# A mixer with separate weight slots per kind of slab, deferred copies, paired backward steps, and the last head's outputs issued among the output projection

### Which function is being tuned?

```python
c_act = silu(c)
sh1, sc1, g1, sh2, sc2, g2 = split(c_act @ w_ada + b_ada, 6)
h = rmsnorm(x, norm1_g) * (1 + sc1) + sh1
proj = h @ w_in                        # 5120 columns: [pool | q | k | v | g], 1024 each
pooled = window_mean(u_pool) - u_pool  # windows 2/4/8/16, four groups of 256 channels
pool_out = (pooled @ pool_w) * pool_scale
qh, kh = rotary(q) * dh**-0.5, rotary(k)          # 4 heads of 256
ret = retention_fwd(qh, kh, v) + retention_bwd(qh, kh, v)   # chunks of 128, 16 per head,
                                       # a state of 256 x 256 carried in either direction
ret = ret * rsqrt(mean(ret * ret) + EPS)
ret_out = silu(g) * ret
x = x + g1 * (concat([pool_out, ret_out]) @ w_out)
h2 = rmsnorm(x, norm2_g) * (1 + sc2) + sh2
x = x + g2 * ((silu(h2 @ w_gate) * (h2 @ w_up)) @ w_down)   # d_ff 5632
out = rmsnorm(x, final_g)
```

### What was edited?

Memory is laid out by hand: each buffer has a fixed offset, and two buffers that share bytes order each other. In the mixer the slabs of `w_in` have a ring of three slots of their own and those of `w_ada` a ring of two; `w_in` loads are issued ahead of the phase that uses them, and the rotary tables one pair ahead. Some operations at the end of a step (the bf16 copy of the state; the reciprocal and the scaled copy of the outputs) are put on a list and issued at the start of the next step. The backward chain goes in pairs of chunks: one transpose group and one copy for two. It runs beside the q groups, the outputs of a head run beside its g groups and the next head's k and v groups. The last head's output steps are issued between the groups of the output projection, which reads them from on-chip memory in place of DRAM; the barrier is gone, five of the `w_out` slabs are cast by their own load, and three go through DRAM as before. The normed rows of the first row tiles go to DRAM (`h2d`) and come back; the first gate and up pass takes the token tiles in the order 0, 2, 3, 1, and `h2T` has another layout, in which the 512 columns of a matmul are four runs of 128.

```diff
+    win_order = [("p", 3), ("p", 2), ("p", 1), ("p", 0)]
+    for h in range(NH):
+        win_order += [("k", h), ("v", h), ("q", h), ("g", h)]
+    win_base = {"p": 0, "q": 1024, "k": 2048, "v": 3072, "g": 4096}
+    ring_in = Ring([sW[0], sA[0], sW[1]])
+    ring_ada = Ring([sW[2], sA[1]])
+    slabs_in = {}
+    win_n = [0]
+
+    def prefetch_in(upto):
+        while win_n[0] < min(upto, len(win_order)):
+            key = win_order[win_n[0]]
+            flat, B_ = ring_in.load(w_in[(win_base[key[0]] + key[1] * 256) // 256])
+            slabs_in[key] = (v256(flat), B_)
+            if 2 <= win_n[0] < 2 + NWS:
+                precast_out(win_n[0] - 2)
+            win_n[0] += 1
+
+    prefetch_in(1)
+    for g_ in (3, 2, 1, 0):
+        sc.dma("pool", d_pw[g_], pw[:, g_], pool_w[g_].rearrange("(cc p) d -> p cc d", p=128), writes=[B_pw[g_]])
+    prefetch_in(3)
...
+    def cs_load():
+        i = csc[0]
+        csc[0] += 1
+        if i < 8 * NH:
+            sc.dma("sp", d_cs[i % 2], csb[i % 2].rearrange("p a b -> p (a b)"), cs[i % 4], writes=[B_cs[i % 2]])
...
+            cs_load()
...
+    deferred = []
+
+    def flush():
+        while deferred:
+            deferred.pop(0)()
...
+    def k_tr(h, ns_, dirn):
+        s_ = h % 2
+        col = h if dirn == "f" else 4 + h
+        kT = kvT[s_][0]
+        j = (ns_[0] // 2) % 2
+        w = 256 * len(ns_)
+        base = 256 * (ns_[0] % 2) if len(ns_) == 1 else 0
...
-        sc.op("pe", fn, reads=[Bk[n // 4], B_small], writes=[PB[7]])
-        sc.op("act", lambda e: e.activation(out=kdt[j], in_=PTb[7][:, 0:256], func=AF.Copy, scale=kd[:, col:col + 1]),
+        sc.op("pe", fn, reads=[B_kt[s_][ns_[0] // 4], B_k[s_], B_small], writes=[PB[7]])
+        dst = kdt2[j].rearrange("p a b -> p (a b)")[:, base:base + w]
+        sc.op("act", lambda e: e.activation(out=dst, in_=PTb[7][:, base:base + w], func=AF.Copy, scale=kd[:, col:col + 1]),
               reads=[B_T], writes=[PB[7], B_kdt[j]])
-        return j
...
-            o, Bo = Sb_all[:, n - 1, :], B_Sb[n - 1]
-        sc.op("act", lambda e: e.activation(out=o, in_=st, func=AF.Copy), reads=[Bs], writes=[Bo])
+            o, wr = Sb_all[:, n - 1, :], [B_Sb[n - 1]] + ([B_SbR] if first else [])
+        deferred.append(lambda: sc.op("act", lambda e: e.activation(out=o, in_=new, func=AF.Copy), reads=[Bn_], writes=wr))
 
     def bchain(h):
         prev = None
-        for n in list(range(NCH - 1, 0, -1)) + [None]:
+        pairs = [(14, 15), (12, 13), (10, 11), (8, 9), (6, 7), (4, 5), (2, 3), (1,), None]
+        for pr in pairs:
             if prev is not None:
-                k_delta(h, prev[0], prev[1], "b", prev[0] == NCH - 1)
-            prev = None if n is None else (n, k_tr(h, n, 4 + h))
+                for q_, n in enumerate(sorted(prev, reverse=True)):
+                    k_delta(h, n, "b", n == NCH - 1, 6 - q_)
+            if pr is not None:
+                k_tr(h, pr, "b")
+                prev = pr
+            else:
+                k_tr(h, (0, 1), "f")
             yield
 
     def outs(h):
-        kT, Bk = kvT[h % 2][0], B_k[h % 2]
...
-            sc.op("act", lambda e: e.activation(out=retn[p], in_=PS[5][:, 0:256], func=AF.Copy, scale=rs),
-                  reads=[Bs], writes=[PB[5], B_retn[p]])
+
+            def late():
+                sc.op("dve", lambda e: e.reciprocal(out=rs, in_=sd), writes=[Bs])
+                sc.op("act", lambda e: e.activation(out=retn[p], in_=PS[5][:, 0:256], func=AF.Copy, scale=rs),
+                      reads=[Bs], writes=[PB[5], B_retn[p]])
+            deferred.append(late)
...
+            if h == NH - 1:
+                dst, wr = qT[:, :, ns], [B_qo[n]]
+            else:
+                r4 = (n // 2) % 3
+                hs = slice((n % 2) * 128, (n % 2) * 128 + 128)
+                dst, wr = rstg[r4][:, :, hs], [B_rstg[r4]]
+            sc.op("dve", lambda e: e.tensor_tensor(out=dst, in0=PTb[3][:, 0:256].rearrange("p (a b) -> p a b", b=128),
                                                   in1=sgT[:, :, ns], op=ALU.mult),
...
         for r in range(NCH + 2):
             if r < NCH - 1:
-                k_delta(h, r, fj[0], "f", r == 0)
-            if r < NCH - 2:
-                fj[0] = k_tr(h, r + 1, h)
+                k_delta(h, r, "f", r == 0, 6)
+            if r % 2 == 0 and r + 2 < NCH - 1:
...
+    rounds = [0]
+
+    def run_producer(gen, cons, rate):
+        acc = 0.0
+        it = iter(gen)
+        while True:
+            flush()
+            try:
+                next(it)
+            except StopIteration:
+                return
+            rounds[0] += 1
+            while (mstate[0] * 2 + mstate[1]) * 140 < (rounds[0] - 1) * 48 and rounds[0] >= 2:
+                mod_step()
+                break
+            acc += rate
+            while acc >= 1.0:
+                acc -= 1.0
+                next(cons, None)
...
+    for gi in (3, 2, 1, 0):
+        prefetch_in(4 - gi + 2)
+        run_producer(pool_steps(gi), pcons if pcons is not None else iter(()), 1.0)
+        if pcons is not None:
+            drain(pcons)
+        pcons = pool_cons(gi)
+    pos = 4
+    ocons = pcons
+    for h in range(NH):
+        s_ = h % 2
+        prefetch_in(pos + 3)
+        run_producer(alternate(rope_steps(("k", h), kvT[s_][0], B_k[s_], B_kt[s_]), v_steps(h)), ocons, 1.0)
+        drain(ocons)
+        bc = bchain(h)
+        prefetch_in(pos + 5)
+        run_producer(rope_steps(("q", h), qT, B_qR, B_qT), bc, 1.0)
+        prefetch_in(pos + 6)
+        ocons = outs(h)
+        run_producer(g_steps(h), chain_gens(bc, ocons), 0.625)
+        pos += 4
+    while mstate[0] < len(mod_jobs):
+        mod_step()
...
+    swo = [sW[1], sW[2], sW[0], slot("wo3", o_KV0 + 8192), slot("wo4", o_CS)] + [slot(f"wo{5 + i}", o_hT + i * 8192) for i in range(3)]
...
+    def load_wo(i):
+        flat, B_, d_ = swo[i]
+        if i < 8 - NWS:
+            sc.dma("pool", d_, flat, w_out[i], writes=[B_])
+        else:
+            sc.dma("pool", d_, flat, wsc[i - (8 - NWS)], reads=[B_wsc[i - (8 - NWS)]], writes=[B_])
...
+        bank = obk[0] % 3
+        obk[0] += 1
+
+        def fn(e):
+            ins = None
+            for kc in range(KC):
+                slab = v512(swo[db * 2 + kc // 8][0])
+                lh = ct[ci][:, kc, mo:mo + 128] if kc < KC - 2 else qT[:, kc - (KC - 2), m * 128:(m + 1) * 128]
+                ins = e.matmul(PS[bank][:, :], lhsT=lh, rhs=slab[:, kc % 8, :], start=(kc == 0), stop=(kc == KC - 1))
+            return ins
+        sc.op("pe", fn, reads=[swo[db * 2][1], swo[db * 2 + 1][1], B_ct[ci], B_qo[m], B_qR], writes=[PB[bank]])
...
+    def reload_h2(t):
+        for m4 in range(4):
+            sc.dma("sp", d_h2l[t], h2T[t][:, m4].rearrange("p a b -> p (a b)"), h2d[t * 4 + m4], reads=[B_h2d[t * 4 + m4]], writes=[B_h2[t][m4]])
...
+    def out_round():
+        if live[0]:
+            flush()
+            if next(ocons, "end") == "end":
+                live[0] = False
+                return False
+            return True
+        return False
+
+    for _ in range(1):
+        out_round()
+    direct_from = None
+    late = None
+    while B_qo[0].w is None:
+        out_round()
+    for m in range(NCH):
+        for db in range(4):
+            flush()
+            wout_group(m, db)
+            if late is not None and db == 0:
+                late()
+                late = None
+            if m > 0 and db in (1, 3):
+                half = db // 2
...
-        prev = norm2_A(m)
+                    d_ = not live[0] and m - 1 >= 12
+                norm2_B(m - 1, half, 3, d_)
+            elif live[0]:
+                out_round()
+                if m + 1 < NCH:
+                    while B_qo[min(m + 1, NCH - 1)].w is None:
+                        out_round()
+                if not live[0]:
+                    direct_from = m
+        late = norm2_A(m)
         if m + 2 < NCH:
...
+        if m == 12:
+            assert not live[0]
+            reload_h2(0)
+            reload_h2(2)
+    reload_h2(1)
...
                     for kc in range(KC):
-                        ins = e.matmul(PS[bank][:, :], lhsT=slab[:, kc, jj * 128:(jj + 1) * 128], rhs=h2T[:, tt, kc, :],
+                        ins = e.matmul(PS[bank][:, :].rearrange("p (a b) -> p a b", b=128), lhsT=slab[:, kc, jj * 128:(jj + 1) * 128], rhs=h2T[tt][:, :, kc, :],
                                        start=(kc == 0), stop=(kc == KC - 1))
...
+        for ti_, tt in enumerate((0, 2, 3, 1) if jp == 0 else (0, 1, 2, 3)):
+            if jp == 0 and ti_ in (1, 2):
+                norm2_B(NCH - 1, ti_ - 1, 2 + ti_, True)
             gate_up(tt, jp, slabs)
```

More of the change, by code:

```diff
@@ L29, in __init__ @@
         self.r = {}
[L30 to L34, removed]
+        self.off, self.end = off, (off or 0) + size
+        self.alias = []
+        self.ok = True
+        if off is not None:
+            self.ok = False
+            for o in Buf.ranged:
```

(156 more changed lines are left out.)

714 lines of the change are left out of this document (269 added, 445 removed).

### What did one profiled run look like?

One profiled execution on the slowest core, in us unless ns is written; L12 is line 12 of the kernel. 1 busy time (PEld: TensorE's weight loads), 2 busy tenths in 40 slices (PEclk: granted clock), 3 DMA queues, 4 the chain that ended last, 5 costly groups with the idle time before them and its releaser, 6 DMA issues.

```text
span 3342.1 us, 39711 instructions; the slowest of 8 cores (3319.3 to 3342.1 us)
## 1 busy us (share of the span) xinstructions
PE 2992.5 (90%) x15184; PEld 1482.5 (44%) x15184; DVE 815.5 (24%) x1422; ACT 623.0 (19%) x1281; POOL 134.9 (4%) x256
## 2 busy tenths in 40 slices
PE   3668868687787779999999999999999999999997
PEld 2433535445454344444444444444444444444443
DVE  1244223334333436631011011100110111212122
ACT  2432212223233334421000000000001000000000
POOL 0010000000000000000000000000000000000010
PEclk8689989898898879999999999999999999999999
DMA  9888364322433045473524242524242275758572
GB/s 199 205 125 135 85 107 79 75 63 57 93 67 90 24 148 189 182 152 79 130 64 97 66 105 57 108 64 107 57 107 48 70 252 189 253 219 289 193 258 111
DMA packets 80283, 417.74 MB, mean 125 GB/s; under 512 B 9824, under 2 KB 19168, under 8 KB 37728
## 3 DMA queue, kind: packets, MB, share of 16 engines
q0 software_dynamic: 36032, 250.10, 33.9%
q1 hardware_dynamic: 44064, 165.09, 13.9%
HBM read 499.57 MB, written 96.47 MB: 178 GB/s over the span
## 4 chain that ended last, share of the span: by engine, by line
PE 78%; DMA 9%; ACT 4%; DVE 4%; issue 3%; another core or an unknown queue 2%; SPq 0%; DVEq 0%; ACTq 0%; POOL 0%; POOLq 0%
PE ps L1127 37%; PE ps L1236 17%; PE ps L569 9%; PE ps L997 6%; PE ps L709 3%; DMA arena<-w_ada 2%; PE ps L315 2%; DMA arena<-cs 2%; DMA catT<-arena 2%; DMA arena<-b_ada 1%; PE ps L1247 1%; DVE arena L757 1%; ACT arena L385 1%; PE ps L810 1%
## 5 line engine op out<-in xcount | busy, mean ns | idle before, releaser
L1127 PE MATMUL ps<-arena 128*128 128x512 bf16 x5632 | 1223.3, 380 | 9.2 <-ACT arena L1031 8.3
L1127 PEld LDWEIGHTS ps<-arena 128*128 128x128 bf16 x5632 | 550.7, 98 | 674.9 <-issue 17.4
L1236 PE MATMUL ps<-arena 128*128 128x512 bf16 x2640 | 570.0, 379 | 0.0
L569 PE MATMUL ps<-arena 128*128 128x512 bf16 x2048 | 491.8, 398 | 53.0 <-DVE arena L541 25.3
L1236 PEld LDWEIGHTS ps<-arena 128*128 128x128 bf16 x2640 | 258.3, 98 | 311.5
L1133 DVE TENSOR_TENSOR arena<-ps,arena 128x512 bf16<-128x512 f32 x176 | 121.8, 692 | 1122.1 <-PE ps L1127 1110.8
L569 PEld LDWEIGHTS ps<-arena 128*128 128x128 bf16 x2048 | 202.6, 102 | 300.9 <-issue 101.8
L1131 ACT ACTIVATE arena<-ps 128x512 f32<-128x512 f32 x176 | 105.0, 597 | 1075.4 <-PE ps L1127 1075.4
L997 PE MATMUL ps<-arena 128*128 128x512 bf16 x1024 | 225.6, 381 | 8.7 <-DMA arena<-wsc 8.5
L315 PE MATMUL ps<-arena 128*1 128x256 bf16 x768 | 125.2, 333 | 91.7 <-DVE arena L836 38.4
L997 PEld LDWEIGHTS ps<-arena 128*128 128x128 bf16 x1024 | 99.7, 98 | 128.1 <-issue 12.6
(11 more groups left out here) (103 smaller groups left out, 1495.4 us busy)
## 6 DMA issues: line engine op xcount, KB each, us to landing
arena<-wsc POOLq DMA_DIRECT2D x88, 1024.0 KB, 7.7
arena<-w_ada POOLq DMA_DIRECT2D x48, 1024.0 KB, 23.7
arena<-x SPq DMA_DIRECT2D x32, 1024.0 KB, 18.2
arena<-w_gate POOLq DMA_DIRECT2D x22, 1024.0 KB, 8.5
arena<-w_up POOLq DMA_DIRECT2D x22, 1024.0 KB, 10.5
actd<-arena SPq DMA_DIRECT2D x88, 256.0 KB, 2.1
arena<-w_in POOLq DMA_DIRECT2D x20, 1024.0 KB, 12.1
wsc<-w_down POOLq DMA_DIRECT2D x20, 1024.0 KB, 15.0
```

Of the source, the lines that this page charges most:

```text
L569: ins = e.matmul(PS[bank][:, :], lhsT=slab[:, kc, fc * 128:(fc + 1) * 128], rhs=hT[:, kc, tt * 512:(tt + 1) * 512], start=(kc == 0), stop= ...
L1127: ins = e.matmul(PS[bank][:, :], lhsT=slab[:, kc, jj * 128:(jj + 1) * 128], rhs=h2T[:, tt, kc, :], start=(kc == 0), stop=(kc == KC - 1))
L1236: ins = e.matmul(PS[bo + m][:, :], lhsT=chv[:, a, m * 128:(m + 1) * 128], rhs=slab[:, a, :], start=(j == 0), stop=(j == NFC - 1))
```

### What were the times without the change?

| what | value |
|---|---|
| time before, median of 3 runs | 3339.92 us (3337.89 to 3340.07) |
| the profiled execution: its own time | 3343.63 us |
| its span on the slowest core (3319.3 to 3342.1 over the cores) | 3342.1 us |
| granted TensorE clock, mean of each core | 0.941 to 0.947 |
| TensorE busy | 2992.5 us, 90% of the span |
| VectorE, ScalarE busy | 815.5 us, 623.0 us |
| chain that ended last, by engine | PE 78%, DMA 9%, ACT 4%, DVE 4%, issue 3% |

### What did the forecast say?

TensorE was taken as busiest up to 1147 us, busy 722 of 902 us at clock 0.90. Idle 120 + clock 35 + tail 40 - 5 for rows through DRAM = 190 us; 3340 - 190 = 3150 us, range 3080 to 3230.

### Did it help?

The kernel now needs 4.9% less time.

The kernel after takes 3172.61 us (median; 3170.64 to 3179.79), the kernel before 3339.92 us. The ratio is 0.9505 with a 95% interval of 0.9486 to 0.9524, so about 167 us are gone. The profiled executions span 3342.1 us before and 3170.4 us after, 171.7 us less.

What follows compares the result with a forecast made beforehand.

Steps and rivals of the forecast that it cites:

- Separate rings and prefetch: Mixer, before the modulation matmuls and their small transposes: separate weight rings and prefetch take away about 60 of 85 us idle.
- a false name: Before the modulation matmuls: the VectorE line named as releaser should long have been done; late weight slabs were read instead.
- Pairs and deferred copies: Before the state matmuls, which wait for ScalarE's copy of the transposed k: about 30 of 34 us idle go.
- Idle time, 120 us forecast: TensorE up to 1147 us: of 180 us idle, 120 go (60, 30 and 30), with 60 left.
- 30 elsewhere: TensorE up to 1147 us: the smaller waits, beyond those before modulation and state matmuls, give about 30 us.
- The clock, 35 us forecast: TensorE's 722 us busy up to 1147 us: denser work lifts the clock from 0.90 to about 0.95, some 35 us.
- The tail, 40 us forecast: Last head's outputs alone and output weights loading, 1147 to 1230 us: 83 us becomes about 43, 40 us saved.
- The way to end slower: Gate and up matmuls reading four runs: feed-forward's 1817 us 15% slower, 270 us back, 3420 us; chance of slower 0.04.

### Why was the prediction right in its time and wrong in its cause?

The forecast was 3150 us, in a range of 3080 to 3230 us, a gain of 190 us; 3172.6 us were measured, a gain of 167 us. The main cause of the outcome: TensorE's idle time in the mixer fell from 180 to 85 us, its busy time there by 36.5 us at a higher clock, and the last head's output steps moved under the output projection (tail and projection together 44.4 us shorter). The largest single gain that runs isolate is the prefetch of the rotary tables. Undone alone it costs 56 us by the ratios (65 us by the start of gate and up), and done alone in the kernel before it gives 65 us (ratio 0.9804).

- "Separate rings and prefetch should take about 60 of the 85 us" that TensorE idled before the modulation matmuls, because weight slabs were late in a shared ring: this step failed. The wait fell by 22 us, to 63, and in another way: 74.5 us behind VectorE went, and the wait for the weight slabs of `w_ada`, which the rings were to take away, grew from 10.6 to 61.6 us. In the kernel before VectorE was held for 103 us by rotary tables loaded at their use, in order with stores that wait for VectorE itself, and so it freed late the PSUM bank that the modulations use. With the tables loaded ahead in the kernel before, 32 of the 74.5 us went. With the old shared ring put back, and each load at its use, the kernel took 3101 us, about 70 us less. As built, the rings share one issue order, and a `w_ada` load stands behind a `w_in` load that waits for its slot. With separate rings kept and the `w_ada` loads issued two jobs ahead, these waits were gone from the mixer and the kernel took 3100 us: the order was the fault, not the rings.
- The sign that was there to see: the trace named a VectorE line as the releaser, the forecast took that for a false name, and it did not ask what VectorE waited for. VectorE's own waits name the rotary tables, 103 us.
- Pairs and deferred copies "about 30 of the 34 us" before the state matmuls: the waits did fall, from 41.5 to 3.6 us over the mixer and the tail. But the pairs have little part in it. With single chunks, one per projection group for most of the chain, the kernel took 3180 us and the waits behind the state update stayed at 3.9 us. With two single chunks per group, which share one PSUM bank, they were 77 us: what counts is that two steps do not follow each other on one bank, and a projection group between them was enough. The ScalarE copy that the forecast names stands in ScalarE's order behind the copy of the state, which waited 239.5 us for VectorE's update. The deferral, which moves the copy of the state to the next step, is worth 26 us by the ratios and 41 us by the start of gate and up: that is what the kernel lost with the copies issued at once and a third state buffer (ratio to the kernel before 0.9584 in place of 0.9505).
- Idle time, 120 us forecast, came to 95.5 us: 22 in place of 60 before the modulations, 33 in place of 30 before the state matmuls, 40 in place of 30 elsewhere. The clock, 35 us forecast, came to 36.5 us, with a mean granted clock of 0.95 as assumed (1.00 is 2.4 GHz, and 1.2 GHz is the other level). It rose as TensorE idled less: 0.90 with 180 us idle in the mixer, 0.95 with 85, and 0.99 with 33, where the `w_ada` waits were gone too.
- The tail, 40 us forecast, came to 44.4 us for tail and output projection together. With the last head's steps run alone but without the barrier, 25.6 us of it come back; the other 19 us then go with the removed barrier, the earlier loads and the step layout, which no run tells apart.
- The way to end slower, matmuls slowed by reading four separate runs, did not happen: 1223.7 us against 1223.3 us for the 5632 gate and up matmuls.

So it was in part luck that the total came out near: two errors in opposite directions met. The rings and the prefetch of weights were credited with 60 us and, as issued, cost some 70 us (85 by the ratios); the tables' prefetch was credited with nothing and gave about 60. What made up the remainder is only in part isolated.

What stays open: undone one at a time, tables (56 us), deferral (26), covered last head (26) and pairs (some 9) come to about 117 us; the order of the weight loads cost 70 to 85. That leaves some 120 to 135 us that no single undoing shows, or some 95 us with the losses read from the start of gate and up. Traces suggest the order of the steps. In the kernel before with only the tables ahead, 42 us still stand before the modulation matmuls, which follow an output step on the same bank, and 60 us before state and output matmuls; in the kernel after, where the modulations go ahead of that step and each consumer step has a projection group behind it, these are about 1 and 6 us. That was read, not isolated, and the parts need not add up, since waits cover each other.

### What carries over to other kernels?

Where a wait names an engine that is off the critical path, look up what that engine waited for before naming a cause; here tables of 512 KB loaded at their use held up VectorE and, through one PSUM bank, TensorE. Separate buffers do not separate loads that are issued in one order: put each load into the order where its slot comes free, or a prefetch that waits for a slot blocks the loads behind it. The Trainium skill, "DMA: Bandwidth & Descriptors", section "Rules for kernel authors", advises to issue a DMA early and wait for it late; the tables agree (56 to 65 us), and the `w_in` prefetch shows the limit of it: issued early it took away some 11 us of its own waits and made other loads late, for 62 us.

### What did the runs show that had not been expected?

A matmul whose 512 moving columns are four runs of 128, with 4096 bytes from one to the next, takes as long as one that reads them in one run: 380 ns mean and 1223.7 us in sum, against 380 ns and 1223.3 us.
